# First norm's squares added on GpSimd and VectorE, and the third turn's gate unit run before the first down unit, in a free bank

## The chip, the core and the metric

The kernel runs on one core of a Trainium2 chip. The metric is the time of one execution on the device, in microseconds (us). The core has a matrix engine (TensorE, PE in the profile; its weight loads are PEld), VectorE (DVE), ScalarE (ACT), GpSimd (POOL), and SyncE (SP), whose queue starts most transfers. They run side by side and wait for one another by semaphores. Matmul results go to PSUM (eight banks: `acc` has four, `gu` two, `mx` two); the other tiles lie in SBUF.

## The reference

The input is x, 256 tokens of 1024 features in float32. There are two layers; each adds half a SwiGLU feed-forward, then a mixer (an S5 state space model in layer 0, stick-breaking attention in layer 1), then half a feed-forward again. A last norm follows.

```
def rms_norm(x, g):
    y = x * rsqrt(mean(x * x, axis=-1) + 1e-6)
    return y * g
def swiglu_ffn(h, w_in, w_out):              # w_in 1024 x 5632, w_out 2816 x 1024
    gate, up = split(h @ w_in, 2)
    return (silu(gate) * up) @ w_out
h = x
for layer in range(2):
    h = h + 0.5 * swiglu_ffn(rms_norm(h, ffn1_norm[layer]), ...)
    h = h + mixer(rms_norm(h, mix_norm[layer]), ...)
    h = h + 0.5 * swiglu_ffn(rms_norm(h, ffn2_norm[layer]), ...)
return rms_norm(h, final_norm)
```

## The kernel before

Activations are held transposed: features on the 128 partitions in eight blocks, 256 tokens along the free dimension. Weights come as a stream of "units" of 128 x 1024 numbers, loaded by SyncE in a fixed order into `raw` (three slots). ScalarE rounds each to `w_hi` (`split_hi`, L364), VectorE forms the remainder `w_lo` (`split_lo`, L803), each in a ring of four slots. A unit of numbers is multiplied as three products (high by high, high by low, low by high; `three`, L1299 to L1301), so that a unit costs 24 matmuls of 256 columns. The activations are split the same way: `g_hi` on ScalarE (L496), `g_lo` on VectorE (`low_part`, L943).

A feed-forward has 22 hidden blocks f = 0 to 21. Each needs a gate unit and an up unit (column units, eight input blocks each, into a bank of `gu`), then the scaling by the norm's reciprocal root `rstd` (`scale_gu`, L813), silu on ScalarE (L374), the product (`hidden_high`, L820), and its high and low halves (`round_h` L378, `hidden_low` L827); then a down unit adds it to `acc`. All orders are written out by hand for each engine. A turn f of the first feed-forward (`prep_turn`) runs gate f, up f and down f - 1 on TensorE. Beside them this stage prepares the S5 mixer: GpSimd computes its parameters and powers (`s5_rates`, `s5_half_angles`, `s5_powers`), VectorE forms one of twelve products per turn from f = 3 on (`s5_product`, L979 to L985), GpSimd copies them in place (`s5_pad`), TensorE turns them, and then GpSimd and VectorE build tables (`s5_tables`, `s5_rotation`).

The norm is not applied to the input of the matmuls, but by `scale_gu` behind them. Its mean of squares is a matmul with a tile of ones: ScalarE squares two feature blocks at a time (L510; pair 0 into `ssq`, the others into one of two places in `tmp`), and in the first norm TensorE multiplies each of the four pairs by ones (`first_squares`, L1421 and L1422, between the pairs of the first two units). In the later norms the pairs are first added elementwise on GpSimd (`norm`, L1940) or VectorE (L1041), and one pair of matmuls follows (`squares`). In both, ScalarE takes the root (`root`, L388) and VectorE the reciprocal (L937, 1.75 us).

The order in the opening is: units 0 and 1 (gate and up of f = 0) in halves, with the squares; unit 2 and unit 3 (gate and up of f = 1); unit 4 (down 0); unit 5 (gate 2); unit 6 (up 2); unit 7 (down 1); and so on. On VectorE it is `w_lo` of units 0 and 1 in halves with the `g_lo` blocks, `w_lo` 2, `w_lo` 3, then the reciprocal, the scaling, `w_lo` 4, the hidden block, `w_lo` 5. On ScalarE the sines of the half angles (`s5_angles`, L541 and L542), for which GpSimd's `s5_powers` waits, stand behind the first hidden block, and ScalarE waits ahead of the root for `par_ready` from GpSimd's `s5_rates`.

Of the kernel before, what the change touches and what calls it, by code (L numbers as in the profile page):

```python
# [43 lines left out]
RING = 4  # L44
# [56 lines left out]
def trunk(nc, x_in, gains, last_gain, wstream, lam_re, lam_im, log_dt, b_re, b_im, c_re, c_im, skip, out):  # L101
    with ExitStack() as ctx:
# [156 lines left out]

        def two_squares(p):  # L260
            return tmp[:, p % 2, 0:2, :].rearrange("p k t -> p (k t)")
# [94 lines left out]
        def _(act):  # L356
# [44 lines left out]
            def ffn_first(n, norm_index):  # L401

                root(norm_index)
# [387 lines left out]
        def _(dve):  # L791
# [42 lines left out]
            def ffn_first(n, norm_index):  # L834

                root(norm_index)
# [97 lines left out]
            def root(n):  # L934

                dve.wait_ge(root_ready, n + 1)
                dve.reciprocal(rstd[:, :], rstd[:, :]).then_inc(rstd_ready, 1)  # L937
                dve.wait_ge(rstd_ready, n + 1)
# [69 lines left out]
            def prep_turn(f):  # L1008
# [13 lines left out]
                scale_gu(f % 2, g0 + 2)  # L1022
# [197 lines left out]
            split_lo(2)  # L1220
            split_lo(3)
# [71 lines left out]
        def _(pe):  # L1293
# [123 lines left out]
            def first_squares(p):  # L1417

                pe.wait_ge(sq_ready, p + 1)
                pair = two_squares(p) if p else ssq[:, :]  # L1420
                pe.matmul(mx[:, 1, 0:SEQ], ones[:, :], pair[:, 0:SEQ], start=p == 0, stop=False)  # L1421
                mm = pe.matmul(mx[:, 1, 0:SEQ], ones[:, :], pair[:, SEQ:2 * SEQ], start=False, stop=p == KB // 2 - 1)  # L1422
                if p:
                    mm.then_inc(sq_added if p < KB // 2 - 1 else sum_ready, 1)
                if p == KB // 2 - 1:
                    pe.sem_inc(sq_added, 1)

# [10 lines left out]
            def ffn_first(n, norm_index):  # L1438
# [12 lines left out]
                else:  # L1451
                    for pair in range(KB // 2):
# [9 lines left out]
                        if pair:  # L1462
                            first_squares(pair - 1)
                    first_squares(KB // 2 - 1)

            def ffn_second(n):
# [9 lines left out]
                column_unit(first_bank(n, 1)[:, 0:SEQ], g % RING)  # L1476
                pe.wait_ge(lo_ready, g + 2)
                column_unit(first_bank(n, 1)[:, SEQ:2 * SEQ], (g + 1) % RING)
                if n in KEPT:
                    return  # L1480
                pe.wait_ge(lo_ready, g + 3)
# [96 lines left out]
            def prep_turn(f):  # L1578
# [3 lines left out]
                pe.wait_ge(gu_scaled, f - 1)  # L1582
                if f == NF - 1:
                    g0 -= 1
                pe.wait_ge(lo_ready, g0 + 1)
                column_unit(gu[:, f % 2, 0:SEQ], g0 % RING)
# [7 lines left out]
                column_unit(gu[:, f % 2, SEQ:2 * SEQ], (g0 + 1) % RING)  # L1594
# [330 lines left out]
        def _(pool):  # L1925
# [153 lines left out]
            pool.tensor_scalar(neg_ident[:, :], ident[:, :], -1.0, None, ALU.mult).then_inc(neg_ready, 1)  # L2079
            s5_rates()  # L2080
# [21 lines left out]
def lay_out(a):  # L2102
# [38 lines left out]
    ffn(a["ffn1_w_in"][0], a["ffn1_w_out"][0])  # L2141
    for c in range(KB):
        columns(a["s5_w_in"][0], c)
# [57 lines left out]
```

## Time and profile before

| what | value |
|---|---|
| median of 3 runs | 1002.95 us (1001.84 to 1003.02) |
| profiled execution, span from first to last instruction | 999.6 us |
| the page gives no own time of the profiled execution; the median is above its span by | 3.35 us |
| TensorE, VectorE, ScalarE, GpSimd busy | 987.1, 744.5, 571.2, 114.4 us |
| TensorE's granted clock, mean | 0.999 of full |
| VectorE's `g_lo` 4 and 5 | until 10.77 us |
| VectorE's `w_lo` 3 | 15.55 to 16.77 us |
| root's table load on ScalarE | 1.28 us from 15.78 us |
| VectorE's addition of 128 x 512 squares (L1041), alone | 0.69 us |
| `w_hi` of a whole unit, `w_lo` of a whole unit | 1.05 us, 1.23 us (1.14 behind another) |
| TensorE's down unit 0 | starts 22.72 us, last matmul before it 22.35 us |
| GpSimd's filler memset before the powers | 21.61 to 23.41 us |

Times of instructions are counted from the start of the span. A matmul's record is longer than its share of time, since they overlap: the distance between starts is what it costs (0.12 us for 256 columns). An engine name with q is the engine's queue of issues.

### The profile page before, as it was taken

Reading aid. Unit: us, or ns where it says so; the run is one execution under the profiler, and the core shown is the slowest. Engines: PE = TensorE matmul, PEld = TensorE weight load, DVE = VectorE, ACT = ScalarE, POOL = GpSimd, SP = SyncE. Lnnn points to the kernel's source line nnn. Section 1 sums busy time; section 2 is a strip of 40 time slices with the busy share of each in tenths; the row PEclk is TensorE's granted clock in tenths of the full one; section 3 lists DMA queues with packets and bytes.
Section 4 is the critical chain, followed back from the end, with each engine's and each line's share of the span. In section 5 each row is a group of like instructions: output and inputs, shape, how many; then the busy total and the mean of one; then the engine's idle time right before and its main releaser. Section 6 shows DMA issues by size and latency. Waiting matters only on the chain.

```text
span 999.6 us, 19015 instructions
## 1 busy us (share of the span) xinstructions
PE 987.1 (99%) x7304; PEld 904.0 (90%) x7304; DVE 744.5 (74%) x922; ACT 571.2 (57%) x794; POOL 114.4 (11%) x144
## 2 busy tenths in 40 slices
PE   8999999999999999999999999999999999999997
PEld 8999999989999888888898888888899898888886
DVE  5789986889976777777687777776566587666666
ACT  7444447573365655555465555555599765555555
POOL 4854138100001000000010000001000010000000
PEclk9999999999999999999999999999999999999999
DMA  7555555443075565666646666566544256655563
GB/s 253 192 174 183 170 177 164 149 132 121 23 218 184 183 196 185 190 183 191 196 148 214 189 188 190 184 180 193 186 126 125 85 154 218 190 192 188 190 190 108
DMA packets 49049, 172.57 MB, mean 173 GB/s; under 512 B 6097, under 2 KB 6097, under 8 KB 48977
## 3 DMA queue, kind: packets, MB, share of 16 engines
q1 hardware_dynamic: 48544, 170.99, 54.3%
q8 instruction: 54, 0.88, 0.4%
q10 hardware_dynamic: 432, 0.55, 0.2%
q14 instruction: 19, 0.15, 0.0%
HBM read 170.47 MB, written 1.05 MB: 172 GB/s over the span
## 4 chain that ended last, share of the span: by engine, by line
PE 73%; DVE 13%; POOL 6%; ACT 4%; issue 4%; DMA 1%; SPq 0%; DVEq 0%; POOLq 0%; ACTq 0%
PE mx L1314 11%; PE gu L1314 11%; PE mx L1317 6%; PE gu L1317 6%; PE acc L1356 4%; PE gu L1299 4%; PE gu L1300 4%; PE gu L1301 4%; DVE w_lo L803 4%; PE acc L1360 2%; PE gu L1356 2%; PE mx L1356 2%; PE acc L1343 2%; PE acc L1345 2%; PE acc L1347 2%
## 5 line engine op out<-in xcount | busy, mean ns | idle before, releaser
L803 DVE TENSOR_TENSOR w_lo<-raw,w_hi 128x1024 fp32r<-128x1024 f32 x258 | 324.3, 1266 | 91.0 <-ACT w_hi L364 90.4
L364 ACT ACTIVATE w_hi<-raw 128x1024 fp32r<-128x1024 f32 x259 | 270.5, 1052 | 80.8 <-DMA raw<-wstream_dram 22.3
L1299 PE MATMUL gu<-g,w_hi 128*128 128x256 f32 x560 | 161.4, 288 | 1.5 <-DVE g L943 1.3
L1300 PE MATMUL gu<-g,w_hi 128*128 128x256 f32 x560 | 158.4, 283 | 0.0
L1301 PE MATMUL gu<-g,w_lo 128*128 128x256 f32 x560 | 158.4, 283 | 0.0
L1314 PE MATMUL mx<-g,w_hi 128*128 128x512 f32 x480 | 119.9, 392 | 0.0
L1314 PE MATMUL gu<-g,w_hi 128*128 128x512 f32 x464 | 116.2, 392 | 0.0
L1299 PEld LDWEIGHTS gu<-g,w_hi 128*128 128x128 f32 x560 | 107.3, 192 | 2.3 <-issue 1.5
L1300 PEld LDWEIGHTS gu<-g,w_hi 128*128 128x128 f32 x560 | 107.4, 192 | 0.1
L1301 PEld LDWEIGHTS gu<-g,w_lo 128*128 128x128 f32 x560 | 107.3, 192 | 0.0
L1314 PEld LDWEIGHTS mx<-g,w_hi 128*128 128x128 f32 x480 | 87.0, 189 | 16.0
L1314 PEld LDWEIGHTS gu<-g,w_hi 128*128 128x128 f32 x464 | 83.8, 188 | 15.6
L374 ACT ACTIVATE tmp<-tmp 128x256 f32<-128x256 f32 x68 | 28.4, 418 | 108.8 <-DVE tmp L813 86.6
L1940 POOL TENSOR_TENSOR ssq<-ssq,tmp 128x512 f32<-128x512 f32 x12 | 18.5, 1538 | 583.6 <-ACT tmp L510 583.6
L877 DVE TENSOR_TENSOR w_lo<-raw,w_hi 128x1024 fp32r<-128x1024 f32 x58 | 70.8, 1223 | 16.2 <-ACT w_hi L479 16.2
L1317 PEld LDWEIGHTS mx<-g,w_lo 128*128 128x128 f32 x480 | 65.5, 190 | 4.7
L1317 PEld LDWEIGHTS gu<-g,w_lo 128*128 128x128 f32 x464 | 63.2, 190 | 4.7
L1317 PE MATMUL mx<-g,w_lo 128*128 128x256 f32 x480 | 66.9, 282 | 0.0
L479 ACT ACTIVATE w_hi<-raw 128x1024 fp32r<-128x1024 f32 x57 | 60.0, 1053 | 11.1 <-PE mx L1317 5.1
L1317 PE MATMUL gu<-g,w_lo 128*128 128x256 f32 x464 | 64.6, 282 | 0.0
L820 DVE TENSOR_TENSOR tmp<-tmp 128x256 f32<-128x256 f32 x88 | 40.5, 460 | 12.3 <-ACT tmp L374 11.6
L1299 PE MATMUL acc<-h_hi,w_hi 128*128 128x256 f32 x168 | 48.4, 288 | 0.1
(309 smaller groups left out, 1927.1 us busy)
## 6 DMA issues: line engine op xcount, KB each, us to landing
raw<-wstream_dram SPq DMA_DIRECT2D x318, 512.0 KB, 3.7
x<-x_in_dram SPq DMA_DIRECT2D x4, 256.0 KB, 5.9
raw<-wstream_dram SPq DMA_DIRECT2D x3, 256.0 KB, 5.7
out_dram<-x_tok SPq DMA_DIRECT2D x3, 256.0 KB, 2.0
gain_row<-last_gain_dram SPq DMA_DIRECT2D x1, 512.0 KB, 4.4
raw<-wstream_dram ACTq DMA_DIRECT2D x1, 256.0 KB, 4.6
s_memory<-b_re_dram SPq DMA_DIRECT2D x1, 256.0 KB, 4.6
s_memory<-b_im_dram SPq DMA_DIRECT2D x1, 256.0 KB, 5.2
```

The source lines that it names most:

```text
L364: act.activation(weights(unit)[0], raw[:, s_raw, :], ACT.Copy).then_inc(hi_ready, 1)
L374: act.activation(tmp[:, f % 2, 2, :], tmp[:, f % 2, 0, :], ACT.Silu).then_inc(silu_ready, 1)
L479: act.activation(w_hi[:, n0 % RING, :], raw[:, n0 % RAW, :], ACT.Copy).then_inc(hi_ready, 1)
L803: dve.tensor_tensor(lo, raw[:, n % RAW, :], hi.bitcast(F32), ALU.subtract).then_inc(lo_ready, 1)
L820: dve.tensor_tensor(tmp[:, m, 3, :], tmp[:, m, 2, :], tmp[:, m, 1, :], ALU.mult).then_inc(h_ready, 1)
L877: dve.tensor_tensor(w_lo[:, n0 % RING, :], raw[:, n0 % RAW, :], w_hi[:, n0 % RING, :].bitcast(F32), ALU.subtract).then_inc(lo_ready, 1)
L1299: pe.matmul(dst, a, hi, start=start, stop=False, skip_group_check=check)
L1300: pe.matmul(dst, a, lo, start=False, stop=False, skip_group_check=check)
L1301: return pe.matmul(dst, b_, hi, start=False, stop=stop, skip_group_check=check)
L1314: pe.matmul(bank.rearrange("p (r t) -> p r t", r=2), w_hi[:, s, P * kb:P * kb + P], g_both[:, :, kb, :], start=kb == 0, stop=False, skip_g ...
L1317: last = pe.matmul(bank[:, 0:SEQ], w_lo[:, s, P * kb:P * kb + P], g_hi[:, kb, :], start=False, stop=kb == KB - 1, skip_group_check=True)
L1356: pe.matmul(kept_bank(d).rearrange("p (i t) -> p i t", i=2), w_hi[:, s, at:at + P], h_kept[:, 2 * p + r, :, :], start=p == 0 and r == 0, s ...
```

## The change

In the first norm, pairs 1 and 2 of the squares are added to `ssq` on GpSimd (two instructions, ahead of `s5_rates`) and pair 3 on VectorE (between `w_lo` 2 and `w_lo` 3), and TensorE runs a single pair of ones-matmuls between units 2 and 3. In the first block `w_hi` 4 and `w_lo` 4 come ahead of the root, and `w_hi` 5 and `w_lo` 5 ahead of the silu and the product. Units 4 and 5 of the stream are exchanged: gate 2 runs in unit 4, down 0 in unit 5. Block f = 2 takes bank 0 of `mx` in place of bank 0 of `gu`, and gate 2 has no wait for the scaling of f = 0.

```diff
+        def gate_bank(f):
+            return mx[:, 0, :] if f == 2 else gu[:, f % 2, :]
...
@@ scalar, ffn_first
+                if n == 0:
+                    split_after(0)
+                    root(0)
+                    split_after(1)
+                    silu(0, 0)
+                    round_h(0, 0)
+                    return
...
@@ vector, ffn_first
+                if n == 0:
+                    split_after(0)
+                    root(0)
+                    scale_gu(0, 2, first_bank(0, 0))
+                    split_after(1)
+                    hidden(0, 1, h_tile(0, 0))
+                    return
...
@@ vector, prep_turn
-                scale_gu(f % 2, g0 + 2)
+                scale_gu(f % 2, g0 + 2, gate_bank(f))
...
@@ vector, opening
             split_lo(2)
+            dve.wait_ge(sq_ready, KB // 2)
+            dve.wait_ge(sq_added, 2)
+            dve.tensor_tensor(ssq[:, :], ssq[:, :], two_squares(3), ALU.add).then_inc(sq_added, 1)
             split_lo(3)
...
@@ tensor
-            def first_squares(p):
-
-                pe.wait_ge(sq_ready, p + 1)
-                pair = two_squares(p) if p else ssq[:, :]
-                pe.matmul(mx[:, 1, 0:SEQ], ones[:, :], pair[:, 0:SEQ], start=p == 0, stop=False)
-                mm = pe.matmul(mx[:, 1, 0:SEQ], ones[:, :], pair[:, SEQ:2 * SEQ], start=False, stop=p == KB // 2 - 1)
...
-                        if pair:
-                            first_squares(pair - 1)
-                    first_squares(KB // 2 - 1)
...
@@ tensor, ffn_second
                 column_unit(first_bank(n, 1)[:, 0:SEQ], g % RING)
+                if n == 0:
+                    squares(0)
                 pe.wait_ge(lo_ready, g + 2)
                 column_unit(first_bank(n, 1)[:, SEQ:2 * SEQ], (g + 1) % RING)
                 if n in KEPT:
                     return
+                if n == 0:
+                    pe.wait_ge(lo_ready, g + 3)
+                    column_unit(mx[:, 0, 0:SEQ], (g + 2) % RING)
+                    g += 1
...
@@ tensor, prep_turn
-                pe.wait_ge(gu_scaled, f - 1)
+                if f > 2:
+                    pe.wait_ge(gu_scaled, f - 1)
                 if f == NF - 1:
                     g0 -= 1
-                pe.wait_ge(lo_ready, g0 + 1)
-                column_unit(gu[:, f % 2, 0:SEQ], g0 % RING)
+                if f > 2:
+                    pe.wait_ge(lo_ready, g0 + 1)
+                    column_unit(gu[:, f % 2, 0:SEQ], g0 % RING)
...
-                column_unit(gu[:, f % 2, SEQ:2 * SEQ], (g0 + 1) % RING)
+                column_unit(gate_bank(f)[:, SEQ:2 * SEQ], (g0 + 1) % RING)
...
@@ gpsimd, opening
+            for p in range(1, 3):
+                pool.wait_ge(sq_ready, p + 1)
+                if p > 1:
+                    pool.wait_ge(sq_added, p - 1)
+                pool.tensor_tensor(ssq[:, :], ssq[:, :], two_squares(p), ALU.add).then_inc(sq_added, 1)
             s5_rates()
...
@@ lay_out
+    stream[[4, 5]] = stream[[5, 4]]
```

## Rows read from the trace of the kernel before

**Rows 1.** By stretch: length, busy PE, PEld, DVE, ACT, POOL (us), clock, DMA, GB/s.
```profile
0.00:30.00 30.00, 27.31 (x197) 26.15 (x198) 18.10 (x28) 21.12 (x35) 15.46 (x35) 1.00 0.76 247
30.00:204.00 174.00, 174.00 (x1734) 173.48 (x1733) 146.40 (x145) 89.47 (x136) 78.40 (x90) 1.00 0.54 173
204.00:212.00 8.00, 6.96 (x59) 6.79 (x58) 6.80 (x8) 3.27 (x6) 0.13 (x1) 1.00 0.40 125
```

**Rows 2.** Who waited for whom: us in total, times, longest.
```profile
PE acc L1299 <- DVE g L827: 1.0, 1, 1.0
...
DVE tmp L813 <- PE gu L1301: 2.3, 2, 1.9
DVE s_memory L994 <- POOLq L2059: 2.1, 1, 2.1
...
DVE s_memory L979 <- POOLq L2004: 1.3, 1, 1.3
```

**Rows 3.** The chain that ended last, in order of time.
```profile
13.64 1.18 POOL par L1951
...
41.37 2.29 DVE s_memory L979
...
141.24 1.90 POOL s_memory L2039
...
177.93 0.69 DVE s_memory L994
...
207.17 0.69 DVE tmp L813
```

**Rows 4.** Timeline, TensorE and VectorE: start, length, instruction.
```profile
25.67 0.28 PE L1299 MATMUL gu<-g,w_hi 128*128 128x256 f32 x1
...
31.43 0.28 PE L1299 MATMUL acc<-h_hi,w_hi 128*128 128x256 f32 x1
...
64.98 0.41 DVE L827 TENSOR_TENSOR h_lo<-tmp,h_hi 128x256 fp32r<-128x256 f32 x1
...
65.99 0.28 PE L1299 MATMUL acc<-h_hi,w_hi 128*128 128x256 f32 x1
```

**Rows 5.** Timeline of the opening: TensorE, ScalarE, VectorE, GpSimd in turn.
```profile
14.99 0.59 PE L1421 MATMUL mx<-tmp,ones 128*128 128x256 f32 x2
...
15.85 0.59 PE L1421 MATMUL mx<-tmp,ones 128*128 128x256 f32 x2
...
9.96 0.62 ACT L510 ACTIVATE tmp<-x 128x512 f32<-128x512 f32 x1
...
11.80 0.62 ACT L510 ACTIVATE tmp<-x 128x512 f32<-128x512 f32 x1
...
17.08 0.47 ACT L388 ACTIVATE rstd<-mx,eps 128x256 f32<-128x256 f32 x1
...
22.89 0.21 ACT L541 ACTIVATE par<-par 128x32 f32<-128x32 f32 x1
...
23.87 1.06 ACT L364 ACTIVATE w_hi<-raw 128x1024 fp32r<-128x1024 f32 x1 [0.64 <-DMA raw<-wstream_dram]
...
11.13 0.69 DVE L1216 TENSOR_TENSOR w_lo<-raw,w_hi 128x512 fp32r<-128x512 f32 x1 [0.36 <-ACT w_hi L753]
11.74 0.87 DVE L943 SCALAR_TENSOR_TENSOR g<-x,gain,g 128x256 fp32r<-128x256 f32 x2
13.40 1.23 DVE L803 TENSOR_TENSOR w_lo<-raw,w_hi 128x1024 fp32r<-128x1024 f32 x1 [0.79 <-ACT w_hi L364]
...
23.50 0.86 POOL L1971 TENSOR_TENSOR par<-par 128x32 f32<-128x32 f32 x1
```

**Rows 6.** GpSimd additions (ns: min/median/max), and VectorE beside one.
```profile
L1940 POOL TENSOR_TENSOR ssq<-ssq,tmp x12: 1290/1472/2385, 297.3 to 810.4; 128x512 f32<-128x512 f32 x12
...
308.04 1.29 POOL L1940 TENSOR_TENSOR ssq<-ssq,tmp 128x512 f32<-128x512 f32 x1 [9.31 <-ACT tmp L510]
...
308.10 1.51 DVE L943 SCALAR_TENSOR_TENSOR g<-x,gain,g 128x256 fp32r<-128x256 f32 x1
```

More of the change, by code:

```diff
@@ L1415, in squares @@
                 mm.then_inc(sum_ready, 1)
-            def first_squares(p):
-                pe.wait_ge(sq_ready, p + 1)
-                pair = two_squares(p) if p else ssq[:, :]
-                pe.matmul(mx[:, 1, 0:SEQ], ones[:, :], pair[:, 0:SEQ], start=p == 0, stop=False)
-                mm = pe.matmul(mx[:, 1, 0:SEQ], ones[:, :], pair[:, SEQ:2 * SEQ], start=False, stop=p == KB // 2 - 1)
[L1423 to L1426, printed above, removed]
             def tokens_first():
```

## The prediction

> **What bounds the kernel now.** I read four views, in this order.
>
> First the busy time by stretch [rows 1]. TensorE is busy without a break from 30 to 204 us, and has an idle microsecond between 204 and 212. So matmul time taken away before 204 looks as if it were worth its full length. That is the thing to test.
>
> Second, who waited for whom in the first quarter [rows 2]. TensorE waited 1.0 us for `g L827`, the low half of the last hidden block (f = 21) of the first feed-forward. TensorE reaches the end of that feed-forward before VectorE does. What TensorE gains earlier only makes this wait longer, unless VectorE comes earlier too.
>
> Third, the chain that ended last [rows 3]. From 13.64 us it isn't on TensorE. GpSimd computes the S5 parameters; VectorE, which had waited 1.3 us for them [rows 2], starts the first product at 41.37. Then the chain stays on VectorE, with some ScalarE, until GpSimd takes it over at 141.24. It is back on VectorE at 177.93, after a wait of 2.1 us for GpSimd, and stays there to the scaling of f = 21 at 207.17. After that the mixer follows.
>
> Fourth, how far VectorE is ahead of TensorE in between. The low half of f = 5 ends at 64.98 + 0.41 = 65.39 and its down unit starts at 65.99 [rows 4]: 0.60 us, the smallest margin of the product turns that I found. So there are two tracks: a matmul track, and a GpSimd/VectorE track that sets the end of the stage at about 210. The change is worth what it does to the second.
>
> **Part 1, matmuls removed.** Four pairs of ones-matmuls, 0.86 us each (14.99 to 15.85 [rows 5]), become one pair: 3 x 0.86 = 2.58 us less TensorE work. Part of the old ones filled waits for the weight halves. This is a gain of the matmul track alone.
>
> **Part 2, the exchange.** Gate unit f = 2 runs before down unit 0. A unit is 24 matmuls, (31.43 - 25.67)/2 = 2.88 us [rows 4]. The work is the same; down unit 0 gets 2.88 us more time for its hidden block, which hides the later root. Before, TensorE was held only about 0.25 us there. Bank `mx` 0 is free, so nothing waits for it. The DMA stream has the same bytes in the same places: no price.
>
> **Part 3, the additions.** This is where a price comes in. GpSimd now adds pairs 1 and 2, VectorE pair 3. Such an addition takes GpSimd 1.29 us when alone and up to 2.38 us [rows 6]; VectorE's takes 0.69 us (about 0.6 right behind another instruction; the table above has the lengths that aren't in a row). They also get in each other's way. At 308.04 GpSimd starts an addition; a `g_lo` of VectorE issued at 308.10 takes 1.51 us in place of 0.43 (two take 0.87 at 11.74 [rows 5]), and ends 0.28 us after the addition [rows 6]. Whichever starts first holds the other up.
>
> The Trainium skill, "SBUF — State Buffer", section "SBUF: two separate sides", states this as an exclusive lock held for a whole instruction, for a VectorE operation with two inputs in SBUF against a GpSimd one that reads SBUF. If the two instead shared the rate, about half of the hold-ups counted below would be left and the sum would be near 1003.8; the row agrees with the full block, which gives the sum below.
>
> Now the opening, step by step, from the rows of before [rows 5].
>
> Square 1 ends at 9.96 + 0.62 = 10.58. With 0.16 us from releaser to start (ScalarE's exponential ends at 13.48, GpSimd's first parameter instruction starts at 13.64 [rows 3]), GpSimd could start at 10.74; a `g_lo` runs until 10.77. Addition 1: 10.77 to 12.05.
>
> VectorE's second half of `w_lo` for unit 1 starts at 11.13 before. Now it is held until 12.05 and ends at 12.65, not 11.8: +0.9.
>
> Square 2 ends at 12.42, so addition 2 waits behind that instruction and runs 12.65 to 13.9. The two `g_lo` behind it (0.43 each), mixed with GpSimd's first parameter instructions, end at about 14.9 to 15.1 instead of 12.61. There was 0.79 us of slack here, as VectorE waited for `w_hi` 2 until 13.40 [rows 5]. Then `w_lo` 2 (1.14) ends at 16.2 against 14.6: +1.6.
>
> Addition 3 takes 0.6, `w_lo` 3 ends at 18.4 against 16.8.
>
> TensorE: unit 2 from 16.25 to 19.13, the squares 0.86 to 19.99, the sum readable at about 20.1. ScalarE takes the root at about 20.25, before at 17.08: +3.2 us. It is no longer ahead of unit 2, and unit 2 is late. ScalarE does `w_hi` 4 and the table load (1.28) in that time: hidden.
>
> Behind the root: before, the half angles (L541) came 22.89 - 17.08 = 5.81 us later, with `w_hi` 5 (1.04) between; now `w_hi` 5 lies before the silu, hidden in VectorE's 1.75 us reciprocal, and L541 comes after 4.9 us, at about 25.1. They end at 25.5. Then `w_hi` 6 starts at 25.45, before 23.87: +1.6. VectorE's `w_lo` 6 waits for it and comes as late. From here both follow their old pattern, 1.6 us late.
>
> GpSimd's powers start at 25.6 in place of 23.50. Its own work doesn't bound them: rates end about 16.4 instead of 15.5, and the filler memset ends 1.2 us later, at 24.7. Of the 2.1 us some comes back: the first instruction took 0.86 us for want of the memory, where nothing blocks it now, and then GpSimd gets about one instruction through per VectorE instruction, so it keeps VectorE's shift. The first product comes at about 43.1: +1.7.
>
> **The sum.** Chain +1.7 us. From 41 to 210 nothing gives it back: VectorE waits for TensorE only twice, 2.3 us together [rows 2], at 158.9 and 170.0, and both lie ahead of its 2.1 us wait for GpSimd, which hides them. TensorE meets down unit 1 at about 31.9 instead of 31.43 (it waits for `w_lo` 7, which ended at 30.35 before and is 1.6 late), and the first product turns hold it again: at f = 5 the half is ready at 67.1. The 2.58 us saved are eaten by waits there and at the end. Price of the change +1.7 on the profiled span of 999.6: 1001.3. The page gives no own time of that execution beside its span; the median of the runs is 3.35 us above the span, and I carry that: 1004.6 us.
>
> Bounds. Below: if the additions fell only into gaps, `w_lo` 2 would end at 14.63 as before, unit 2 at 17.55, the root at 18.6; then L541 comes at 18.6 + 4.9 = 23.5, its pair ends 0.6 later than before, `w_hi` 6 starts at 23.87 as before, and the product is 0 to 0.4 late. Above: each addition at the longest row (2.38 instead of 1.29) adds 1.1, so +2.8 with one on the chain, +3.9 with both. I take the middle, since the row with one `g_lo` behind an addition is the nearest case. No bound below nothing: GpSimd's chain can't start before `par_act` at 13.48, and only luck in its collisions makes it shorter, perhaps 0.4 us (one instruction).
>
> **The rivals.**
>
> A, the forecast: hold-ups shift the root and through it the GpSimd/VectorE chain, +1.2 to +2.4; 1004.6.
>
> B, no effect: the collisions are mild, or GpSimd catches up; the matmul gain vanishes in the wait for f = 21. Chain 0 to +0.8, time 1003.0 to 1003.7. For it: the additions start in gaps of VectorE of 0.36 and 0.79 us. Against it: GpSimd's 1.29 us is longer than either.
>
> C, the other side, faster: the end of the stage follows TensorE after all, for one because a saved wait moves the VectorE track too. Then 2.58 us less what used to fill gaps (about 0.9 before unit 1's second half), plus 0.25: 1.9 us, 1001.0. It decides only from the point where VectorE's f = 21 is ready before TensorE asks; at present it is 1.0 us late.
>
> D, more than one addition runs long: +2.4 to +3.9, 1005.4 to 1006.9.
>
> E, the clock. The granted clock is 1.00 in all of the first 30 us [rows 1], with TensorE idle for 2.7 of them. The new gaps are at most 1.1 us each, but there are four of them before 16.3, about 2.5 us together. If the clock fell to 1.2 GHz there, a unit would take twice its 2.88 us: +2.9 more for unit 2, 1007.5. The Trainium skill, "TensorE: Matmul & The Clock Gate", section "What's actually happening", says that recent activity decides between the two levels; by it 1007.5 would be possible, by the row it isn't likely.
>
> **How the numbers follow.** A 0.55, B 0.21, C 0.07, D 0.14, E 0.03. Likeliest 1004.6. For 8 in 10 I take most of A, B and D: 1002.4 to 1006.2. A difference under 0.2% (2.0 us) can't be told from none. C gives 0.05 over the bound on the fast side; on the slow side are D, E and the upper third of A (0.18), together 0.35; the rest, 0.60, is the same.
>
> **What would show it.** In the profile after: the second `w_lo` half of unit 1 at 1.4 to 1.6 us instead of 0.69; the root (L388's line) at 20 us; `s_memory` L979's first product at 43 us; TensorE idle at down unit 5 and over 1.5 us before f = 21's block, its total busy time about 2.5 us less; f = 21's scaling at about 208.9. The prediction is wrong if the first product starts at 41.4, or if it starts late and the scaling doesn't; then the chain has give that I don't see.

## The result, and the profile after

The changed kernel takes 1003.64 us (median of 21 runs, 1002.36 to 1005.41), the kernel before 1002.01 us beside it (21 runs, 1001.17 to 1003.09). The ratio is 1.0016, 95% interval 1.0010 to 1.0022: slower by 1.6 us, less than the 0.2% that the prediction took as the bound. The forecast was 1004.6, +1.7 us on a median of 1002.95; that median was 0.9 us high.

The changed kernel's profiled execution took 1005.41 us, the slowest of its 21, with a span of 1003.7. So its page shows more than the median's loss, and a second profile of the same kernel is read below.

The opening in the timeline: GpSimd (lines of `par` are its parameters and powers), VectorE, ScalarE, TensorE. L1234 is `w_lo` in halves, L961 `g_lo`, L814 `w_lo`, L392 the root, L552 the half angles, L1986 the first power.

```profile
10.56 1.28 POOL L2099 TENSOR_TENSOR ssq<-ssq,tmp 128x512 f32<-128x512 f32 x1 [8.28 <-ACT tmp L521]
12.39 1.55 POOL L2099 TENSOR_TENSOR ssq<-ssq,tmp 128x512 f32<-128x512 f32 x1 [0.55 <-ACT tmp L521]
...
26.18 0.25 POOL L1986 TENSOR_TENSOR par<-par 128x32 f32<-128x32 f32 x1 [2.30 <-ACT par L553]
...
11.03 1.36 DVE L1234 TENSOR_TENSOR w_lo<-raw,w_hi 128x512 fp32r<-128x512 f32 x1 [0.36 <-ACT w_hi L764]
12.31 1.91 DVE L961 SCALAR_TENSOR_TENSOR g<-x,gain,g 128x256 fp32r<-128x256 f32 x2
14.14 1.33 DVE L814 TENSOR_TENSOR w_lo<-raw,w_hi 128x1024 fp32r<-128x1024 f32 x1
15.40 0.78 DVE L1241 TENSOR_TENSOR ssq<-ssq,tmp 128x512 f32<-128x512 f32 x1
...
20.89 0.47 ACT L392 ACTIVATE rstd<-mx,eps 128x256 f32<-128x256 f32 x1 [1.71 <-PE mx L1435]
...
25.70 0.21 ACT L552 ACTIVATE par<-par 128x32 f32<-128x32 f32 x1
...
14.28 0.45 PE L1320 MATMUL gu<-g,w_hi 128*128 128x256 f32 x1 [0.50 <-DVE g L961]
14.53 0.41 PE L1321 MATMUL gu<-g,w_hi 128*128 128x256 f32 x1
14.74 0.42 PE L1322 MATMUL gu<-g,w_lo 128*128 128x256 f32 x1
```

Against [rows 5]: the first addition holds the `w_lo` half (1.36 us in place of 0.69), the second the two `g_lo` (1.91 in place of 0.87), and the root comes at 20.89 in place of 17.08. The last three lines are 0.21 to 0.25 us apart, where unit 2 before took 0.12 each: the clock. The windows of TensorE say the same; the eighth figure is the granted clock (columns as in rows 1).

```profile
8.00:12.00 4.00, 2.98 (x22) 2.51 (x21) 3.08 (x6) 4.00 (x10) 1.28 (x1) 1.00 0.95 311
12.00:16.00 4.00, 3.06 (x17) 2.85 (x18) 4.00 (x5) 2.97 (x5) 3.45 (x4) 0.81 0.59 194
16.00:20.00 4.00, 4.00 (x28) 4.00 (x27) 2.63 (x3) 2.57 (x3) 3.50 (x7) 0.77 0.86 263
20.00:24.00 4.00, 4.00 (x32) 3.89 (x32) 2.57 (x3) 2.80 (x4) 3.38 (x7) 1.00 0.98 314
```

The chain that ended last, against [rows 3], and the waits, against [rows 2]:

```profile
43.05 2.29 DVE s_memory L997
...
143.70 1.90 POOL s_memory L2054
```

```profile
DVE s_memory L1012 <- POOLq L2074: 4.8, 1, 4.8
...
PE gu L1320 <- DVE g L961: 1.8, 3, 0.9
PE acc L1320 <- DVE g L838: 1.8, 1, 1.8
...
PE gu L1320 <- DVE w_lo L1234: 1.1, 1, 1.1
PE gu L1320 <- DVE w_lo L814: 1.0, 1, 1.0
```

The first product is 1.7 us late (43.05, before 41.37), the fourth copy 2.5 (143.70, before 141.24). VectorE's wait for GpSimd's tables has grown from 2.1 to 4.8 us, and TensorE's for f = 21's low half from 1.0 to 1.8. The scaling of f = 21 starts at 210.49, before at 207.17. The rest of the span behind it is 793.2 us, before 792.4; over the profiled executions below it lies between 792.4 and 793.8 us.

For all kernels below I use five stretches of the GpSimd/VectorE chain, read from the timeline of each kernel's profiled execution: from the second `w_lo` half of unit 1 (that point moves by up to 0.9 us with the arrival of the inputs) to the first product; to the fourth copy; to GpSimd's tables; to VectorE's first rotation of 512 columns; to the scaling of f = 21. The last is 29.2 us in every one. "Lead" is how long before the first product GpSimd's last power ends: 0.15 us means that the product waits for GpSimd, 2 us or more that it waits for something else. "Margin" is how long after the fourth copy TensorE's last matmul for turning the last kernels starts (`ssq` with `ident`).

| kernel | start | to product | lead | to copy | to tables | margin | to rotation | scaling f = 21 |
|---|---|---|---|---|---|---|---|---|
| before | 11.13 | 30.24 | 0.15 | 99.87 | 21.03 | 19.58 | 15.66 | 207.17 |
| changed, first profile | 11.03 | 32.02 | 0.15 | 100.65 | 21.87 | 18.42 | 15.67 | 210.49 |
| changed, second profile | 11.63 | 30.98 | 2.14 | 100.38 | 22.08 | 18.67 | 15.26 | 209.58 |
| exchange alone | 11.20 | 30.09 | 0.15 | 99.91 | 22.01 | 19.37 | 15.25 | 207.71 |
| additions alone | 11.58 | 33.83 | 0.15 | 99.89 | 21.25 | 19.81 | 15.68 | 211.47 |
| all adds on VectorE | 12.03 | 30.94 | 0.15 | 99.88 | 22.19 | 19.17 | 15.28 | 209.57 |
| gaps filled | 11.36 | 30.93 | 0.15 | 100.27 | 22.29 | 18.89 | 15.24 | 209.34 |
| before, GpSimd delayed | 11.75 | 30.97 | 0.15 | 100.31 | 22.26 | 18.86 | 15.27 | 209.80 |
| exchange, TensorE later | 11.79 | 29.68 | 2.14 | 100.25 | 20.95 | 19.94 | 16.05 | 207.96 |
| changed, rotation moved | 11.69 | 31.85 | 2.80 | 99.86 | 22.22 | 19.20 | 13.63 | 208.49 |
| before, rotation moved | 11.19 | 29.96 | 0.15 | 99.87 | 21.28 | 19.84 | 14.89 | 206.44 |
| exchange, rotation moved | 11.22 | 31.68 | 4.11 | 100.42 | 21.93 | 18.86 | 14.04 | 208.54 |

### The profile page after: what moved, and what is told of

Its sections match the earlier page's. It is cut to its first block, busy times and chain, and to the rows that moved or that the text cites. A ratio compares the mean times of both kernels' runs of the same rounds, so it can differ in the third digit from the quotient of the medians.

```text
span 1003.7 us, 18994 instructions
## 1 busy us (share of the span) xinstructions
PE 987.4 (98%) x7292; PEld 904.0 (90%) x7292; DVE 746.8 (74%) x923; ACT 570.9 (57%) x794; POOL 117.2 (12%) x146
## 3 DMA queue, kind: packets, MB, share of 16 engines
HBM read 170.47 MB, written 1.05 MB: 171 GB/s over the span
## 4 chain that ended last, share of the span: by engine, by line
PE 71%; DVE 14%; POOL 5%; issue 4%; ACT 4%; DMA 2%; SPq 0%; DVEq 0%; POOLq 0%; ACTq 0%
PE gu L1335 10%; PE mx L1335 10%; PE mx L1338 5%; PE gu L1338 5%; DVE w_lo L814 4%; PE gu L1320 4%; PE acc L1377 4%; PE gu L1321 4%; PE gu L1322 4%; PE gu L1377 2%; PE mx L1377 2%; PE acc L1381 2%; ACT w_hi L368 2%; PE acc L1364 2%; PE acc L1366 2%
## 5 line engine op out<-in xcount | busy, mean ns | idle before, releaser
L814 DVE TENSOR_TENSOR w_lo<-raw,w_hi 128x1024 fp32r<-128x1024 f32 x258 | 324.5, 1267 | 89.1 <-ACT w_hi L368 88.3
L1320 PE MATMUL gu<-g,w_hi 128*128 128x256 f32 x544 | 157.7, 290 | 4.0 <-DVE g L961 1.8
L1321 PE MATMUL gu<-g,w_hi 128*128 128x256 f32 x544 | 154.8, 285 | 0.0
L1322 PE MATMUL gu<-g,w_lo 128*128 128x256 f32 x544 | 154.7, 284 | 0.0
L1320 PEld LDWEIGHTS gu<-g,w_hi 128*128 128x128 f32 x544 | 105.0, 193 | 5.4 <-issue 2.3
L1321 PEld LDWEIGHTS gu<-g,w_hi 128*128 128x128 f32 x544 | 105.2, 193 | 0.1
L1322 PEld LDWEIGHTS gu<-g,w_lo 128*128 128x128 f32 x544 | 105.1, 193 | 0.0
L1335 PEld LDWEIGHTS gu<-g,w_hi 128*128 128x128 f32 x464 | 83.9, 188 | 15.6
L1338 PEld LDWEIGHTS gu<-g,w_lo 128*128 128x128 f32 x464 | 63.2, 190 | 4.6
L1338 PE MATMUL gu<-g,w_lo 128*128 128x256 f32 x464 | 64.6, 282 | 0.0
```

The costliest lines, as they stand in the source:

```text
L814: dve.tensor_tensor(lo, raw[:, n % RAW, :], hi.bitcast(F32), ALU.subtract).then_inc(lo_ready, 1)
L1320: pe.matmul(dst, a, hi, start=start, stop=False, skip_group_check=check)
L1321: pe.matmul(dst, a, lo, start=False, stop=False, skip_group_check=check)
L1322: return pe.matmul(dst, b_, hi, start=False, stop=stop, skip_group_check=check)
L1335: pe.matmul(bank.rearrange("p (r t) -> p r t", r=2), w_hi[:, s, P * kb:P * kb + P], g_both[:, :, kb, :], start=kb == 0, stop=False, skip_g ...
L1338: last = pe.matmul(bank[:, 0:SEQ], w_lo[:, s, P * kb:P * kb + P], g_hi[:, kb, :], start=False, stop=kb == KB - 1, skip_group_check=True)
```

## The experiments

Ratios are to the kernel before on the same chip, with a 95% interval of about 0.1% to either side; the stretches show what the ratio alone can't.

**1. The exchange alone.** The changed kernel with the four pairs of ones-matmuls back on TensorE:

```diff
-            dve.tensor_tensor(ssq[:, :], ssq[:, :], two_squares(3), ALU.add).then_inc(sq_added, 1)
...
+                        if pair:
+                            first_squares(pair - 1)
+                    first_squares(KB // 2 - 1)
...
-                    squares(0)
...
-                pool.tensor_tensor(ssq[:, :], ssq[:, :], two_squares(p), ALU.add).then_inc(sq_added, 1)
```

> The exchange and the new orders alone; the squares are multiplied by ones on TensorE pair by pair, as before. Hold-up theory (the additions make w_lo 2 and with it the root late, and the GpSimd/VectorE chain carries that to the end of the stage): nothing is added, ScalarE does w_hi 4 and the table load ahead of the root, so the root comes at about 18.1 us, the half angles at 23.0, the first product at 41.3 to 41.6; ratio to before 0.9997 to 1.0003. Exchange theory (the exchange itself costs, through the ring of units): the first product again at about 43, ratio 1.001 or more. TensorE theory (the end of the stage follows the matmuls): 0.25 us saved at down unit 0, ratio 0.9997.

1002.00 us against 1001.87, ratio 1.0004 (0.9995 to 1.0013). The first product is where it was (41.29). But GpSimd reaches its tables 1 us later behind the fourth copy than before, and that nobody had expected; the angle powers of GpSimd (L2023 in the changed kernel, L2008 before, L2032 here) and VectorE's `w_lo` of f = 16 in the timeline show where. Before:

```profile
161.78 0.42 POOL L2016 TENSOR_SCALAR par<-par 128x32 f32<-128x32 f32 x1
162.27 0.16 POOL L2046 MEMSET s_memory<- 128x32 f32 x1
...
161.98 1.23 DVE L803 TENSOR_TENSOR w_lo<-raw,w_hi 128x1024 fp32r<-128x1024 f32 x1
```

The exchange alone:

```profile
162.01 1.14 POOL L2040 TENSOR_SCALAR par<-par 128x32 f32<-128x32 f32 x1
163.21 0.16 POOL L2070 MEMSET s_memory<- 128x32 f32 x1
...
161.73 1.27 DVE L814 TENSOR_TENSOR w_lo<-raw,w_hi 128x1024 fp32r<-128x1024 f32 x1
```

Before, the last angle power started 0.20 us ahead of `w_lo` and went through. With the exchange TensorE, and so `w_lo`, is 0.25 us earlier; GpSimd's instruction comes 0.28 us behind it and takes 1.14 us for want of the memory (its kin alone take 0.29). A quarter of a microsecond gained on TensorE costs GpSimd almost one.

**2. The additions alone**, in the old order of units: the other half of the same diff on the kernel before.

> The additions alone, without the exchange: the pair of ones-matmuls stands between units 2 and 3, down 0 is unit 4, and w_hi 4 and w_hi 5 stand where they were. Hold-up theory: root at 20.2 to 20.9 us, the half angles 5.8 us behind it (26.0 to 26.7), w_lo 6 at 27.5 to 28, the first product at 43.5 to 44.5; TensorE idle 2.5 to 3 us ahead of down unit 0; ratio 1.0020 to 1.0032. TensorE theory: 2.58 us of matmuls saved against the idle time ahead of down unit 0, ratio 1.0000 to 1.0005.

1005.79 us, ratio 1.0042 (1.0028 to 1.0056): more than expected. TensorE waits for the low half of f = 0, and is slow in the opening:

```profile
27.03 0.35 PE L1302 MATMUL acc<-h_hi,w_hi 128*128 128x256 f32 x1 [2.75 <-DVE h_lo L827]
```

```profile
12.00:16.00 4.00, 2.51 (x15) 2.31 (x16) 4.00 (x5) 3.40 (x6) 3.37 (x4) 0.88 0.72 226
16.00:20.00 4.00, 4.00 (x26) 4.00 (x26) 1.93 (x3) 1.51 (x2) 3.35 (x9) 0.69 0.67 231
```

Part of the wide difference is the clock in this profiled execution, 0.88 and 0.69. So the price lies in the additions, and the exchange hides over half of it; as the order of units gives it, because the late root no longer stops TensorE, and `w_hi` 5 and `w_lo` 5 are no longer behind it.

**3. All additions on VectorE**, none on GpSimd: pair 1 between the last `g_lo` and `w_lo` 2, pairs 2 and 3 behind `w_lo` 2.

```diff
+            dve.wait_ge(sq_ready, 2)
+            dve.tensor_tensor(ssq[:, :], ssq[:, :], two_squares(1), ALU.add).then_inc(sq_added, 1)
             split_lo(2)
+            for p in (2, 3):
+                dve.wait_ge(sq_ready, p + 1)
+                dve.wait_ge(sq_added, p - 1)
+                dve.tensor_tensor(ssq[:, :], ssq[:, :], two_squares(p), ALU.add).then_inc(sq_added, 1)
...
-                pool.tensor_tensor(ssq[:, :], ssq[:, :], two_squares(p), ALU.add).then_inc(sq_added, 1)
```

> As the changed kernel, but all three additions on VectorE: pair 1 in its gap ahead of w_lo 2, pairs 2 and 3 behind w_lo 2. GpSimd does none, so no instruction of either holds up the other there. Hold-up theory: the second half of w_lo for unit 1 takes 0.69 again, w_lo 2 starts at 13.4, the root comes at about 18.6 us, GpSimd's rates at 13.6, the first product at 41.3 to 41.8; ratio 1.0000 to 1.0005. If instead the later place of the ones-matmuls is the cost and not the hold-ups: root at 20 or later, ratio about 1.0016. TensorE theory: its work is that of the changed kernel, ratio 1.0016 as well.

1003.24 us, ratio 1.0015 (1.0006 to 1.0024): no gain, so this expectation fell. Yet its steps up to the root held. The hold-up of `w_lo` is gone (0.69 us), and the root comes 7.67 us behind the start of the chain (19.70 - 12.03; before 5.95, second profile of the changed kernel 8.54), about where it was expected. But now VectorE's additions hold GpSimd's parameters, so that GpSimd comes late to its filler memset, and its powers start 1.2 us after the second sine has ended, because of its own work:

```profile
24.69 0.21 ACT L553 ACTIVATE par<-par 128x32 f32<-128x32 f32 x1
...
24.23 1.80 POOL L2100 MEMSET s_memory<- 128x2048 f32 x1
...
26.12 1.27 POOL L1989 TENSOR_TENSOR par<-par 128x32 f32<-128x32 f32 x1
```

The ratio is also the one expected if the later place of the ones-matmuls were the cost. The root speaks against that, but no run moves the ones-matmuls without an elementwise addition, so the two aren't fully separated.

**4. The clock's gaps filled.** The changed kernel with small ones-matmuls (7, into a bank not yet in use) in TensorE's waits:

```diff
+                            if pair == 2 and r == 1:
+                                for _ in range(4):
+                                    pe.matmul(acc[:, 0, 0:P], ones[:, :], ones[:, :], start=True, stop=True)
+                            if pair == 3 and r == 0:
+                                for _ in range(3):
+                                    pe.matmul(acc[:, 0, 0:P], ones[:, :], ones[:, :], start=True, stop=True)
```

> As the changed kernel, with seven extra matmuls of ones by ones into a bank that is free then, in the two waits of TensorE between 11 and 14.3 us; they change no result. In the profile of the changed kernel the granted clock is 0.81 and 0.77 from 12 to 20 us, 16 matmuls take 0.21 us in place of 0.12, and unit 2 ends at 19.8 where I had worked out 19.1. Hold-up theory: the clock stays 1.00, the root comes 0.5 to 0.7 us earlier, at 20.2, the first product at 42.4 to 43; ratio 1.0010 to 1.0015. Clock theory (the lower clock is most of the cost): first product at 41.5, ratio 1.0000 to 1.0005.

The granted clock is 1.00 throughout, the root at 19.92 and the first product 1.1 us nearer to its start than in the first profile of the changed kernel. The median isn't better: 1003.71 us, ratio 1.0014 (1.0005 to 1.0023). So the loss doesn't need the lower clock.

**5. The changed kernel again**, beside others and with a second profile.

> The changed kernel once more, for a second profile: its first one was the slowest of its 21 executions, with a lower clock from 12 to 20 us and a late transfer at 129 us. If these belong to that execution: the first product about 30.9 us behind the start of w_lo 1's second half (before 30.2, first profile 32.0), a span 1.5 to 2.5 us above the one before, ratio 1.0010 to 1.0020. If the lower clock comes in every execution: it is below 1.00 from 12 to 20 us again and the first product comes 31.5 to 32 us behind.

1003.31 us against 1001.84, ratio 1.0014 (1.0005 to 1.0023). This profiled execution took 1003.71 us, 0.4 above its median. Its clock is 1.00 from 12 to 20 us:

```profile
12.00:16.00 4.00, 2.47 (x18) 2.27 (x18) 4.00 (x5) 3.45 (x6) 3.38 (x4) 1.00 0.64 228
16.00:20.00 4.00, 4.00 (x31) 3.77 (x31) 3.19 (x4) 2.46 (x3) 3.61 (x6) 1.00 0.72 229
```

The additions hold VectorE just as in the first, but the first product is only 0.74 us later than before, counted from the start. It doesn't wait for GpSimd here. The last power ends at 40.47, 2.1 us ahead of the product, and GpSimd goes on with its next memset; VectorE is held by its own two `w_lo`, these by `w_hi`, and ScalarE had waited 2.25 us for the weights, which landed at 39.10. The chain that ended last says so. Two transfers of weights on it took 5.9 us each (the median of all such loads of this execution is 3.7):

```profile
33.20 5.90 DMA raw<-wstream_dram
...
122.94 5.94 DMA raw<-wstream_dram
```

```profile
40.21 2.48 DVE L814 TENSOR_TENSOR w_lo<-raw,w_hi 128x1024 fp32r<-128x1024 f32 x2 [1.81 <-ACT w_hi L368]
40.62 6.95 POOL L2104 MEMSET s_memory<- 128x8192 f32 x1 [0.15 <-POOL s_memory L1986]
42.61 2.29 DVE L997 TENSOR_TENSOR s_memory<-s_memory 128x2048 f32<-128x2048 f32 x1
```

The rest of the loss comes behind it: 0.51 up to the copy (ScalarE waits 0.49 and 0.17 us for weights at 128.91 and 130.14, where before two `w_hi` ran without a wait at 127.05) and 1.05 up to the tables, of which 0.40 come back behind them. The last angle powers and `w_lo` again:

```profile
162.67 1.96 POOL L2023 TENSOR_TENSOR par<-par 128x64 f32<-128x64 f32 x3
...
162.81 1.32 DVE L814 TENSOR_TENSOR w_lo<-raw,w_hi 128x1024 fp32r<-128x1024 f32 x1
```

Three instructions that take 0.96 us when undisturbed take 1.96 here.

**6. The kernel before, with GpSimd alone delayed**: one more filler memset ahead of the powers, nothing else.

```diff
+            step(pool.memset(c_zero, 0.0))
```

> The kernel before with one more filler memset (1.8 us) on GpSimd ahead of its powers; nothing else changes. Chain theory: the first product comes 1.4 to 1.8 us later (42.8 to 43.2), the matmul track has only 0.6 us of margin at down unit 5, and the scaling of f = 21 moves as much; ratio 1.0013 to 1.0019. TensorE theory: the margin hides most of it, ratio 1.0000 to 1.0005.

1003.62 us, ratio 1.0013 (1.0004 to 1.0021). Nothing of the change is in it, and the time is the changed kernel's. The first product waits for GpSimd, the powers now start at 26.00:

```profile
24.11 1.81 POOL L2083 MEMSET s_memory<- 128x2048 f32 x1
26.00 0.93 POOL L1971 TENSOR_TENSOR par<-par 128x32 f32<-128x32 f32 x1
...
42.72 2.29 DVE L979 TENSOR_TENSOR s_memory<-s_memory 128x2048 f32<-128x2048 f32 x1 [1.82 <-POOLq L2004]
```

Counted from the start of the chain the powers are 1.9 us late, the first product 0.73. Up to the copy 0.44 more are lost (ScalarE waits 0.49 us for weights at 112.18, so such waits aren't a property of the exchange), and 1.23 up to the tables, of which 0.39 come back. This is the chain with all else as it was.

**7 and 8. GpSimd relieved.** In the kernel before and in the changed one, the filler memset of `c_zero` goes behind the powers, and the angle powers go ahead of the third copy, where GpSimd is idle (22.81 us in all before it):

```diff
-            step(pool.memset(c_zero, 0.0))
...
+            step(pool.memset(c_zero, 0.0))
...
-            for i in range(1, 4):
+            s5_pad(1)
+            s5_angle_powers()
+            for i in range(2, 4):
...
-            s5_angle_powers()
```

> The kernel before with GpSimd's work in another order: the 1.8 us filler memset behind the powers, and the angle powers (13 us) ahead of the third copy, where GpSimd is idle. No work is added or removed. Chain theory: the powers start at about 22.5 to 23, the first product at 40.2 to 41.2; the tables start when the kernels' matmuls are done (161.0) instead of 162.27, the rotations at 176.3 to 177; the scaling of f = 21 0.7 to 1.4 us earlier; ratio 0.9986 to 0.9994. TensorE theory: TensorE's work and waits are the same, ratio 1.0000.

> The changed kernel with the same new order on GpSimd. Chain theory: its first product is 0.33 us from being bound by VectorE's own work, so the early part gains at most that; the tables start when the kernels' matmuls are done, at 161.5 to 162 instead of 164.9 to 165.6, so the rotations come 2.5 to 3.5 us earlier than in the changed kernel, and the matmuls saved begin to count; ratio to before 0.9988 to 0.9998. TensorE theory: ratio 1.0015 as the changed kernel.

Before: 1002.55 us, ratio 1.0004 (0.9995 to 1.0013). Changed: 1003.18, ratio 1.0012 (1.0003 to 1.0021). Both missed the expectation. The tables start as soon as TensorE is done (0.44 us behind it), as intended, but the way to the copy has become 101.89 us in place of 99.87. Of these 2.0 us about 0.5 are direct: up to the scaling at 115.64 VectorE's instructions beside the small ones of GpSimd each run a little longer. The other 1.5 come from the third copy, which the small instructions push back by 2.5 us (76.17 us behind the first product, before 73.66), so that it meets two instructions of VectorE in place of one. Here with the relief:

```profile
117.85 4.92 POOL L2039 COPY s_memory<-s_memory 64x2048 f32<-64x2048 f32 x2
...
115.64 0.68 DVE L813 TENSOR_TENSOR tmp<-gu,rstd 128x512 f32<-128x512 f32 x1
...
118.89 2.12 DVE L827 TENSOR_TENSOR h_lo<-tmp,h_hi 128x256 fp32r<-128x256 f32 x1
120.93 2.91 DVE L803 TENSOR_TENSOR w_lo<-raw,w_hi 128x1024 fp32r<-128x1024 f32 x1
```

Before, `h_lo` took 0.41 us there, and only the `w_lo` took 2.91.

**9. The exchange alone, TensorE put later** by two small ones-matmuls (0.43 us) in turn 3, to see whether its lead is what costs GpSimd the microsecond:

```diff
+                if f == 3:
+                    for _ in range(2):
+                        pe.matmul(mx[:, 1, 0:P], ones[:, :], ones[:, :], start=True, stop=True)
```

> The exchange alone (as in the first experiment), with two extra matmuls of ones by ones, 0.43 us, in turn 3, into a part of mx 1 that is free then: they only put TensorE back to where it stood before. In the exchange alone TensorE was about 0.25 us ahead; VectorE's w_lo at 161.7 then started ahead of GpSimd's last angle power and held it up (1.14 us instead of 0.42), and the tables started 22.0 us behind the fourth copy instead of 21.0. Collision theory (a TensorE that is ahead moves that w_lo in front): with the extra matmuls the tables start 21.0 to 21.3 us behind the copy again, and the span is 0.3 to 0.6 us shorter than with the exchange alone, with more work on TensorE; timed, 0.9997 to 1.0003, hardly to be told from 1.0004. If the exchange delays GpSimd in another way: 22.0 us again.

The margin is 19.94 us, as large as before the change, and the tables come 20.95 us behind the copy in place of 22.01, as the collision theory has it (one profiled execution). But the way from there to the rotations is 0.8 us longer, and the time is the same, 1002.61 us, ratio 1.0004 (0.9995 to 1.0013). The span did not come out 0.3 to 0.6 us shorter, as expected: it was 1001.4 us, with the exchange alone 1000.2, since this execution also started its chain 0.6 us later and took 0.9 us more behind the scaling of f = 21. What GpSimd gained in one collision it lost in the next.

**10 to 12. A rotation moved.** If collisions of GpSimd and VectorE just ahead of the rotations are the last step, fewer instructions on GpSimd should help. The fourth small rotation goes from GpSimd to VectorE, which waits there anyway. In the changed kernel (10), in the kernel before (11), and in the exchange alone (12):

```diff
-SMALL_ROTATIONS = 4
+SMALL_ROTATIONS = 3
...
                     if f == FIRST_ROTATED:
                         dve.wait_ge(rot_started, 1)
-                    s5_rotation(SMALL_ROTATIONS + (f - FIRST_ROTATED) // 2, (f - FIRST_ROTATED) % 2)
+                        s5_rotation(SMALL_ROTATIONS, 0)
+                        s5_rotation(SMALL_ROTATIONS, 1)
+                    s5_rotation(SMALL_ROTATIONS + 1 + (f - FIRST_ROTATED) // 2, (f - FIRST_ROTATED) % 2)
```

> The changed kernel with the fourth small rotation (six instructions, 4.4 us on GpSimd at the end of its tables) moved to VectorE, which waited 4.3 us for GpSimd there. Chain theory: the tables end at about 176, VectorE starts the six (2.6 us) when it is free at 176.0 and the next rotation follows at 178.5 to 178.8 instead of 180.33; the scaling of f = 21 1.5 to 1.9 us earlier, TensorE's wait ahead of f = 21's block 0.2 to 0.5 instead of 1.8; ratio to before 0.9995 to 1.0003, against 1.0014 to 1.0016. TensorE theory: no effect, 1.0015.

> The kernel before with the same move. VectorE waited only 2.1 us there. Chain theory: GpSimd ends its tables at 172.5, VectorE is free at 175.9 and has the six done at 178.5 against 177.93: 0.5 us later, less what GpSimd's instructions no longer hold up (0.5 to 0.8 us between 172.7 and 175.8); ratio 0.9997 to 1.0005.

> The exchange alone (squares on TensorE as before, additions taken out), with the fourth small rotation on VectorE instead of GpSimd. In the exchange alone GpSimd reached its tables 22.01 us after its fourth copy where the kernel before took 21.03; in the kernel before with the rotation moved, VectorE's rotations came 0.74 us earlier and TensorE waited 0.3 us ahead of f = 21's block. Theory (what bounds the stage is then GpSimd up to the tables, and the exchange still makes GpSimd meet w_lo there and pays that microsecond): tables 22 us behind the fourth copy, f = 21's scaling at 207.2 or later, ratio 0.9994 to 1.0002, no better than the rotation alone. Rival (the exchange brings TensorE forward and that now reaches the end, since the chain is no longer far behind it): scaling at 206.2 or earlier, ratio 0.9980 to 0.9988.

Changed kernel: 1002.26 us, ratio 1.0003 (0.9994 to 1.0012), as expected; the changed kernel itself had 1.0014 to 1.0016. Kernel before: 1001.04 us, ratio 0.9989 (0.9980 to 0.9998), better than expected. Exchange alone: 1001.06 us, ratio 0.9990 (0.9981 to 0.9999), between my theory of it and the rival, and nearer to the rival. These two are faster than the kernel before by 0.1%, just clear of noise, and than the changed kernel by 0.25%; they can't be told apart. VectorE in the kernel before with the rotation moved:

```profile
173.21 1.23 DVE L803 TENSOR_TENSOR w_lo<-raw,w_hi 128x1024 fp32r<-128x1024 f32 x1
174.35 0.42 DVE L827 TENSOR_TENSOR h_lo<-tmp,h_hi 128x256 fp32r<-128x256 f32 x1
174.69 0.42 DVE L994 TENSOR_TENSOR s_memory<-s_memory,par 128x256 f32<-128x256 f32 x1
...
177.19 0.69 DVE L994 TENSOR_TENSOR s_memory<-s_memory,par 128x512 f32<-128x512 f32 x1
```

and the same place in the kernel before, with GpSimd in the midst of its fourth rotation:

```profile
173.97 1.59 POOL L2055 TENSOR_TENSOR s_memory<-s_memory 128x256 f32<-128x256 f32 x1
...
173.31 1.65 DVE L803 TENSOR_TENSOR w_lo<-raw,w_hi 128x1024 fp32r<-128x1024 f32 x1
174.89 0.95 DVE L827 TENSOR_TENSOR h_lo<-tmp,h_hi 128x256 fp32r<-128x256 f32 x1
```

The 512-column rotations come at 177.19 in place of 177.93 [rows 3] and f = 21's scaling at 206.44 in place of 207.17; TensorE's wait ahead of that block falls to 0.3 us. The rest of the span took 793.8 us in this execution, 1.4 more than before, and it was the slowest of its eleven: the gain stands on the medians. For the exchange with the rotation the theory had held that the lost microsecond ahead of the tables would stay. It stays (tables 21.93 us behind the copy), but from the tables to the 512-column rotations it is now 14.04 us, in the kernel before with the rotation moved 14.89: most of it comes back there. Its profiled execution was the slowest of its eleven (1002.80 us), so its scaling at 208.54 says little of the median.

## Why the prediction was right, and where not

**Two tracks: right.** The end of the stage follows GpSimd and VectorE. Delay GpSimd alone (6) and the kernel loses what the change loses. But the second track isn't GpSimd and VectorE alone: with the new order of units it also waits for weights, as (5) shows. The matmul track's gain is gone in waits: in the second profile TensorE waits 2.3 us for `g` L961, 1.1 and 0.6 us for `w_lo` in the opening, and 1.8 us ahead of f = 21's block. The forecast of 1.5 us or more there was right, that of an idle TensorE at down unit 5 wrong: neither profile of the changed kernel has a wait there above 0.2 us.

**The additions hold up VectorE: right in kind, too large in size.** Forecast for the `w_lo` half 1.4 to 1.6 us, measured 1.36; its end 0.6 us late, where I had said 0.9. The two `g_lo` ended at 14.22, where I had said 14.9 to 15.1, and `w_lo` 2 at 15.47, not 16.2: 0.8 us late in place of 1.6. The root was forecast 9.1 us behind the start of the chain (20.25 - 11.13). It came 9.86 behind it in the first profile, with the lower clock, and 8.54 in the second; before it was 5.95. The Trainium skill, "SBUF — State Buffer", section "SBUF: two separate sides", calls it an exclusive lock for the whole instruction. The opening agrees: the `w_lo` half issued at 11.03 ends 0.55 us behind the addition (10.56 + 1.28 = 11.84), as if it had only begun then. But no run here tried a VectorE operation with one input there.

**+1.7 us at the first product: the step that was mis-sized, and its reason was incomplete.** I put the powers 2.1 us late and let 0.4 of it come back, so that GpSimd alone decides the product. Where the product did wait for GpSimd, more came back: in (6) the powers start 1.9 us late and the product 0.73, in the first profile, with its lower clock, 2.8 and 1.8. In the second profile they start 1.5 us late (25.47, before 23.50) and yet end 1.25 us early (40.47 - 11.63 = 28.84, before 41.22 - 11.13 = 30.09): VectorE stood waiting for weights and held nothing up. What makes the product late there, 0.74 us, is `w_lo` behind late weights. "The same bytes in the same places: no price" was argued from the bytes alone. Each load waits for the `w_lo` three units back, and the order of these has changed (in the second profile three run in a row from 30.54 to 34.41); whether that is what makes the weights late isn't shown. In five of the nine profiles with the new order of units (the second of the changed kernel, the changed one relieved and with the rotation, (9) and (12)) the product waits 2 us or more behind GpSimd's last power, in none of the five with the old order.

That the timed difference, 1.6 us, is so near my 1.7 is thus partly luck. In the second profile it is 0.74 us at the first product, 0.51 at the late weights behind it, and 0.65 net by the collision ahead of the tables, 1.9 together in that one execution; only a part of the first follows my steps.

**"From 41 to 210 nothing gives it back": near in the sum, wrong in its reason.** I had treated the stretch as rigid. From the first product to the fourth copy it nearly is: 99.86 to 99.91 us in six kernels of the table, and 100.27 to 100.65 in the five profiles in which ScalarE waited 0.47 to 0.77 us for weights at 112 or 129 us (one, (9), has 100.25 without such a wait). Behind the copy it isn't: ahead of the tables and ahead of the rotations GpSimd and VectorE collide, and a shift can change there by up to 1.3 us. The collision at 162 us is the one I missed. In the profiles it goes with how far TensorE is behind the fourth copy: with a margin of 19.58 us or more (four kernels of the table) the tables come 20.95 to 21.28 us behind it, with 19.37 or less (eight) 21.87 to 22.29. Thus the exchange, which I priced at nothing, costs GpSimd a microsecond there, of which 0.4 is given back ahead of the rotations: alone it leaves a ratio of 1.0004 that can't be told from none.

**Rival E, the clock: real, at 0.03 underrated.** The granted clock fell to 0.81 and 0.77 of full (a mix of the 1.2 and 2.4 GHz levels) after TensorE's pauses of 0.39, 1.08 and 0.50 us between 10 and 14.3 us. In the second profile the same pauses, 0.37, 1.07 and 0.49 us, left it at 1.00. The Trainium skill, "TensorE: Matmul & The Clock Gate", section "What's actually happening", says that recent activity decides; these two executions have nearly the same pauses and different clocks, so the pauses alone don't foretell it. Of the six profiled executions with the additions and unfilled gaps the clock fell in three (the first profile, the additions alone, the changed kernel relieved), and in none of the others. The cost where it falls is about 1.3 us at the root, read as the way from the `w_lo` half to the root: 9.86 us in the first profile, 8.54 in the second. How often it falls in unprofiled executions isn't known; filling the gaps leaves the median where it is, and the loss is there with a clock of 1.00 too.

**The carried 3.35 us: too much.** It was a median of three runs against one quick execution. In the profiled runs here the execution's own time is 1.7 to 2.8 us above the span, in most of them 1.8. On the median beside which the changed kernel was timed, the same +1.7 gives 1003.7.

**Left open.** Why the weights at 37 to 40, 112 and 129 us come late in some executions. They are also what makes the first product vary by over a microsecond between executions of nearly equal opening: with the exchange alone it comes 30.09 us behind the start, 0.15 behind GpSimd's last power; with the rotation 31.68, where that power had ended at 38.79 and ScalarE waited 1.86 us for weights until 39.42. Also open is which of the kernels at ratio 1.0004 are slower than the kernel before at all, as their intervals hold 1, and how the price of the additions divides between the hold-ups and the later place of the ones-matmuls.

## What to carry to other kernels

When instructions of two engines hold each other up, as those of GpSimd and VectorE do here, don't price an added instruction by its own length, and don't price a moved one at nothing: look for the pairs of instructions whose starts lie within 0.3 us of each other anywhere on the chain, since a shift of either can swap their order and is worth up to a whole instruction of the other. Then ask of each point on the chain what would be the next thing to hold it: here the weights stood close behind GpSimd. An idle engine of the pair isn't a free place for work (7 and 8 filled idle time of GpSimd, pushed its next copy back and lost 2 us on VectorE); an engine that waits for the other is (11 gained 0.1%). And take matmuls off TensorE only where TensorE is what the end of the stage waits for.

## What the runs showed that I had not expected

- A GpSimd instruction of 0.29 us took 1.14 us when it came 0.28 us behind a VectorE `w_lo` of 1.27 us; three instructions that take 0.96 us alone took 1.96 beside another `w_lo`. A GpSimd instruction between two `w_lo` of VectorE costs these little: the pair takes 2.75 or 2.46 us in place of 2.35.
- The first product waited for GpSimd in one execution of the changed kernel and for weights in the other. A transfer of weights of 5.9 us (median 3.7) was on the chain twice.
- The same program with the same pauses of TensorE had a granted clock of 0.81 and 0.77 in one execution and 1.00 in another.
- The first inputs arrive up to 0.9 us apart between executions of the same opening (11.13 to 12.03 us for the same instruction), more than most of the differences studied here. Positions behind a common point say more than positions from the start of the span.
